# Opening of a hybrid layer kernel in another order, with the left-over projections beside VectorE's first sums

## The chip, the cores and the metric

The kernel runs on one core of one Trainium2 chip. The metric is the device time of one execution in microseconds (us), lower being better. "Faster" and "slower" are said of the median over runs of the same program.

## The reference

One decoder layer over 512 tokens of width 1024, all in float32. Two groups of heads read the same input, their outputs are joined and projected, then follows a residual with layer norm, then a feed-forward by retrieval (PEER) with a second residual and layer norm.

```python
proj = x @ w_in            # q_gla, k_gla, v_gla, g_gla, a_gla, q_sb, k_sb, v_sb
# gated linear attention, chunks of 64 tokens, 4 heads
log_a = log_sigmoid(a @ w_gla_gate + b_gla_gate) / 16
b = cumsum(log_a)                                    # within a chunk
o = mask(q*exp(b) @ (k*exp(-b)).T) @ v + q*exp(b) @ state
state = state * exp(b_last) + (k * exp(b_last - b)).T @ v
o_gla = rms_norm(o) * silu(g)
# stick-breaking attention, blocks of 128 queries, 8 heads
z = q @ k.T / 8
w = exp(log_sigmoid(z) + sum of log_sigmoid(-z) over the keys between), s < t
o_sb = rms_norm(w @ v)
x1 = layer_norm(2**0.25 * x + concat(o_gla, o_sb) @ w_out)
# PEER: 8 heads, top 16 of 128 keys on each side, top 16 of the 256 sums
idx, gate = top16(...), softmax(...)
out = sum over 8*16 experts e of gate_e * gelu(u_e . x1) * v_e
y = layer_norm(2**0.25 * x1 + out)
```

## The kernel before

**Stages.** The 512 tokens are four blocks of 128. Ahead of the expert rows stands an *opening*: the input projection for all four blocks (25 tiles) and the whole of block 0's attention, its output projection ("mix"), layer norm and the routing of its first head. Then come 64 *ticks* per block, two expert rows each. Block b+1's attention and routing steps are spread over block b's ticks.

**A projection tile** (`project`, L521) is 8 products over 128 input channels into one PSUM bank, and each float32 product is two matmul instructions: 16 per tile, dealt out as four *quarters* of 4, `("p", (i, q))`, and then a copy out of the bank by ScalarE, `("ev", i)`. Tiles alternate between banks 0 and 1, so a tile waits for the copy of the tile before last. The list `TILES` (L72) gives the order: qs and ks (queries and keys of stick-breaking), vs of block 0, qk (queries and keys of linear attention), a, vg and gg of block 0, and then nine *left-over* tiles, vg, gg and vs for blocks 1 to 3.

**The order of the work** is one hand-written list, `PLAN`, that `opening()` (L106), `window()` (L208) and `make_plan()` (L242) build. Every engine walks it and issues only its own steps, so the list is the order on each engine; between engines semaphores hold. In `opening()` the function `take(n)` puts n quarters of left-over tiles between steps that would wait. Before the routing of head 0 ends, 17 quarters are placed; the other 19 follow at once, and after them the state updates for chunks 2 to 6 (`("su", c)` on TensorE, L564, and `("state", c)` on VectorE, L1025), each waiting for the one before. `linear()` (L196) places the linear attention of blocks 1 to 3 from tick 1 on, `stick()` and `finish()` that of stick-breaking up to tick 41.

**One expert row** is the u and the v vector of one expert, 2 x 1024 floats for each of 128 tokens, gathered by an indirect DMA that GpSimd issues (L514) into one of 8 slots of `ring`. VectorE forms the product sum u . x1 (`dot`, L1175), ScalarE gelu and weight (`weigh`, L935), and then one of two: TensorE adds the v vectors with a diagonal matrix of weights (`values`, L726; 4 matmuls of 128x512 per row into banks 0 and 1), or VectorE adds them to `acc` (`add`, L1184). `is_added` (L44) says which: in block 0 every eighth row from row 24 on. `add` for tick g-1 stands behind the dots and the other steps of tick g. GpSimd issues row n once row n-8 has been used (v_done or add_done), every 16th row waits for its head's routing (`routed`).

**Shared memory.** The slots of the ring also hold the input weights and x transposed during the opening. GpSimd therefore waits ahead of rows 0, 2 and 4 for the last tile that reads vg's weights, gg's weights, and vs's (the last of all):

```python
free = {0: TILE_AT["vg", NB - 1], 2: TILE_AT["gg", NB - 1], 4: TILE_AT["vs", NB - 1]}
```

`wst` holds qk's weights and the small ones first, then three slots (`piece`) for output and query weights, 1 MB each; SyncE loads piece n+3 when the step that uses piece n has been done (L455).

## Time and profile before

| | us |
|---|---|
| median of 3 runs (1669.33 to 1672.22) | 1670.67 |
| the profiled execution | 1668.21 |
| its span in the trace | 1666.2 |
| PE busy | 1389.1 (83%) |
| VectorE (DVE) busy | 1055.7 (63%) |
| ScalarE (ACT) busy | 662.9 (40%) |
| GpSimd (POOL) busy | 602.6 (36%) |

610.16 MB are moved by DMA, 366 GB/s over the span. Busy shares are means over stages that differ: the opening has almost no gathers, the ticks have little else. TensorE's matmuls are pipelined, so their starts tell more than their durations. All times are from the start of the span.

### The profile page before, as it was taken

The page shows a single profiled execution, that of the slowest core. Times are in us where ns is not written, and L with a number is a line of the kernel's source. Part 1 is how long each engine was busy: PE and PEld are TensorE (multiplying, and loading weights), DVE is VectorE, ACT ScalarE, POOL GpSimd, SP SyncE. Part 2 cuts the span into 40 slices and gives each one's busy share as a digit, 9 for nine tenths or more (in the row PEclk, how much of TensorE's full clock was granted, in tenths as well). Part 3 has the DMA queues.
Part 4 walks back from the last instruction along what each step waited for, and adds up shares of the span by engine and source line. Part 5 has one row for each costly group of instructions (what it writes and reads, how often), then busy time and mean ns, then how long its engine had stood idle before and what let it go on. Part 6 is the DMA issues. An engine that isn't in the chain of part 4 may idle for free.

```text
span 1666.2 us, 12735 instructions
## 1 busy us (share of the span) xinstructions
PE 1389.1 (83%) x3756; PEld 664.6 (40%) x3756; DVE 1055.7 (63%) x2408; ACT 662.9 (40%) x1713; POOL 602.6 (36%) x529
## 2 busy tenths in 40 slices
PE   8999979898877889988877788898677788788775
PEld 3444445453333344443333334453333343343322
DVE  0003247776766777776777677677877776677654
ACT  0222225763333358633332376543332333333322
POOL 0000014444344444443434433344444343443541
PEclk9999999999899899998988999999888999999999
DMA  8214359999999999999999999899999999999995
GB/s 284 109 58 144 127 189 390 385 415 414 412 411 414 416 421 415 409 416 412 411 417 416 416 415 382 334 404 417 411 413 416 416 408 416 415 422 422 416 423 216
DMA packets 122934, 610.16 MB, mean 366 GB/s; under 512 B 11617, under 2 KB 44401, under 8 KB 57201
## 3 DMA queue, kind: packets, MB, share of 16 engines
q0 software_dynamic: 73728, 536.90, 78.5%
q1 hardware_dynamic: 49136, 72.44, 12.4%
q8 instruction: 30, 0.49, 0.1%
q14 instruction: 40, 0.32, 0.0%
HBM read 607.21 MB, written 2.10 MB: 366 GB/s over the span
## 4 chain that ended last, share of the span: by engine, by line
PE 42%; DMA 37%; DVE 8%; ACT 7%; issue 3%; POOL 3%; SPq 0%; DVEq 0%; POOLq 0%; ACTq 0%
DMA ring<-in_experts_dram,idx 36%; PE bank L740 23%; PE bank L536 5%; PE bank L539 4%; DVE ring L1181 4%; POOL ring L514 3%; PE bank L708 3%; PE bank L682 2%; ACT small L945 1%; ACT diag L951 1%; PE bank L590 1%; PE bank L619 1%; ACT L941 1%; PE bank L603 1%; ACT L834 1%
## 5 line engine op out<-in xcount | busy, mean ns | idle before, releaser
L740 PE MATMUL bank<-ring,diag 128*128 128x512 f32 x1856 | 923.7, 645 | 252.0 <-ACT diag L951 242.9
L514 POOL DMA_INDIRECT ring<-in_experts_dram,idx x512 | 599.7, 1171 | 1033.5 <-PE bank L740 672.9
L740 PEld LDWEIGHTS bank<-ring,diag 128*128 128x128 f32 x1856 | 363.8, 204 | 740.0 <-issue 384.1
L1181 DVE CUSTOM_DVE_ANT_0 ring<-ring,linear_sb 128x1024 f32<-128x1024 f32 x256 | 311.4, 1222 | 199.8 <-DMA ring<-in_experts_dram,idx 199.1
L1181 DVE CUSTOM_DVE_ANT_0 ring<-ring,x_first 128x1024 f32<-128x1024 f32 x256 | 309.9, 1222 | 161.7 <-DMA ring<-in_experts_dram,idx 160.7
L941 ACT ACTIVATE small<-small 128x2 f32<-128x2 f32 x256 | 51.9, 203 | 671.1 <-DVE small L1181 670.0
L951 ACT ACTIVATE diag<-ident,small 128x128 f32<-128x128 f32 x464 | 163.6, 395 | 8.4
L945 ACT ACTIVATE small<-small 128x1 f32<-128x1 f32 x512 | 122.8, 287 | 8.4
L708 PE MATMUL bank<-wst,x1T 128*128 128x256 f32 x512 | 117.6, 383 | 0.5 <-DVE rt L1117 0.5
L708 PEld LDWEIGHTS bank<-wst,x1T 128*128 128x128 f32 x512 | 98.0, 192 | 26.3 <-issue 13.2
L941 ACT ACT_TABLE_LOAD x67 | 86.0, 1283 | 1.2
L539 PE MATMUL bank<-ring 128*128 128x512 f32 x192 | 84.6, 594 | 0.0
L1044 DVE SCALAR_TENSOR_TENSOR sp_sb<-bank,sp_sb 128x512 f32<-128x512 f32 x20 | 13.7, 687 | 80.4 <-ACT sp_sb L839 80.4
L536 PE MATMUL bank<-ring 128*128 128x512 f32 x128 | 57.6, 614 | 6.5 <-DMA ring<-in_w_in_dram 6.5
L1194 DVE SCALAR_TENSOR_TENSOR acc<-ring,small,acc 128x1024 f32<-128x1024 f32 x48 | 61.1, 1274 | 1.6 <-DVE small L1171 1.5
L539 PEld LDWEIGHTS bank<-ring 128*128 128x128 f32 x192 | 35.8, 190 | 43.6 <-issue 43.6
L1181 DVE DVE_READ_ACCUMULATOR2_ANT small<- 128x1 f32 x512 | 42.1, 82 | 0.0
L536 PEld LDWEIGHTS bank<-ring 128*128 128x128 f32 x128 | 25.2, 198 | 38.1 <-issue 31.6
L1125 DVE MAX8 small<-rt 128x8 f32<-128x128 f32 (+1 forms) x96 | 32.6, 339 | 3.3
L925 ACT ACT_TABLE_LOAD x26 | 33.4, 1283 | 0.5
L1120 DVE MAX8 small<-rt 128x8 f32<-128x128 f32 (+1 forms) x96 | 32.2, 335 | 1.2
L834 ACT ACT_TABLE_LOAD x20 | 25.7, 1283 | 17.0 <-PE bank L593 9.5
(157 smaller groups left out, 929.3 us busy)
## 6 DMA issues: line engine op xcount, KB each, us to landing
wst<-in_w_query_dram SPq DMA_DIRECT2D x32, 1024.0 KB, 25.1
wst<-in_w_out_dram SPq DMA_DIRECT2D x16, 1024.0 KB, 11.5
ring<-in_w_in_dram SPq DMA_DIRECT2D x4, 2048.0 KB, 11.8
ring<-in_experts_dram,idx POOLq DMA_INDIRECT x512, 12.8
ring<-in_xT_dram SPq DMA_DIRECT2D x4, 512.0 KB, 6.8
ring<-in_w_in_dram SPq DMA_DIRECT2D x4, 512.0 KB, 7.7
wst<-in_w_in_dram SPq DMA_DIRECT2D x1, 2048.0 KB, 19.9
out_dram<-acc SPq DMA_DIRECT2D x4, 512.0 KB, 8.7
```

The source lines that it names most:

```text
L514: g.indirect_dma_start(rows[s], None, experts, bass.IndirectOffsetOnAxis(ap=idx[:, col:col + 1], axis=0)).then_inc(landed[s], 16)
L536: mm = t.matmul(bk[:], w_buf[g][:, k, j * P:(j + 1) * P], xT_sb[:, k, :], start=k == 0, stop=k == KC - 1)
L539: mm = t.matmul(bk[:], xT_sb[:, k, j * P:(j + 1) * P], w_buf[g][:, k, :], start=k == 0, stop=k == KC - 1)
L708: mm = t.matmul(bank[ROUTE_BANK][:, 0:QW], x1T[:, k, :], wq[:, k, :], start=k == 0, stop=k == KC - 1)
L740: mm = t.matmul(bank[n][:], diag[:, s, :], rows[s][:, D + n * 512:D + (n + 1) * 512], start=i == 0, stop=i == SLOTS - 1, skip_group_check= ...
L834: act.preload_act_table_set("natural_log_exp_and_others")
L925: a.activation(eb, best, ACT.Exp, bias=nbest, accum_out=esum).then_inc(gexp, 1)
L941: st(a.activation(acts[:, s0:s0 + GROUP], dots[:, s0:s0 + GROUP], ACT.Gelu))
L945: ins = a.activation(wts[:, s:s + 1], acts[:, s:s + 1], ACT.Copy, scale=gates[:, col:col + 1])
L951: a.activation(diag[:, s, :], ident[:], ACT.Copy, scale=wts[:, s:s + 1]).then_inc(diag_done, 1)
L1181: ins = v.tensor_tensor_reduce(u, u, x_sb[b % 2], 1.0, 0.0, ALU.mult, ALU.add, dots[:, s:s + 1])
L1194: v.scalar_tensor_tensor(out=acc[:], in0=rows[s][:, D:2 * D], scalar=wts[:, s:s + 1], in1=acc[:], op0=ALU.mult, op1=ALU.add).then_inc(add_ ...
```

## The change

The opening's order is turned round: qk, a, vg and gg of block 0 are projected first, linear attention of block 0 runs between the tiles of qs and ks, and vs of block 0 comes last, with stick-breaking behind it. State updates for chunks 2 to 6 follow the vg tile that they need (`fill`). Behind the routing of head 0 the list of left-over quarters is not emptied: 15 of 36 are placed in the opening, 2 beside head 1's routing, 8 in tick 0 and 11 in tick 1. The first `EARLY` = 12 rows of block 0 are added by VectorE, so banks 0 and 1 stay with the projections until tick 6, where TensorE waits for all copies. Linear attention of blocks 1 to 3 starts four ticks later (`a = 5 + ...`); stick-breaking then has ticks 16 to 41 and not 12 to 41. Some banks, buffers and waits trade places to fit: qk's weights are the head of the load, ks takes its place in `wst`, vs takes that of qs in the ring. `free` on GpSimd is as before. The diff, with the old body of `opening()` left out where it stands above:

```diff
@@ -38,11 +38,14 @@
+EARLY = 12
 ADDED = {0: (3,), 1: (3,), 2: (1, 5), 3: ()}
+    if b == 0 and i < EARLY:
+        return True
     return 24 <= i < SLOTS - 8 and i % 8 in ADDED[b]
@@ -69,8 +72,8 @@
-TILES = ([("qs", "w", j) for j in range(4)] + [("ks", "w", j) for j in range(4)] + [("vs", "x", 0)] +
-         [("qk", "w", j) for j in range(4)] + [("a", "a", 0), ("vg", "x", 0), ("gg", "x", 0)] +
+TILES = ([("qk", "w", j) for j in range(4)] + [("a", "a", 0), ("vg", "x", 0), ("gg", "x", 0)] +
+         [("qs", "w", j) for j in range(4)] + [("ks", "w", j) for j in range(4)] + [("vs", "x", 0)] +
          [("vg", "x", b) for b in range(1, NB)] + [("gg", "x", b) for b in range(1, NB)] +
@@ -86,9 +89,9 @@
 TURN_BANK = {0: 6, 1: 7, 2: 7, 3: 7}
-MIX_BANKS = {0: (4, 5), 1: (3, 4), 2: (3, 4), 3: (3, 4)}
-X1T_BANKS = {0: (6, 7), 1: (5, 7), 2: (5, 7), 3: (5, 7)}
-MIX_ORDER = {0: (2, 3, 0, 1), 1: (0, 1, 2, 3), 2: (0, 1, 2, 3), 3: (0, 1, 2, 3)}
+MIX_BANKS = {0: (2, 3), 1: (3, 4), 2: (3, 4), 3: (3, 4)}
+X1T_BANKS = {0: (4, 5), 1: (5, 7), 2: (5, 7), 3: (5, 7)}
+MIX_ORDER = {0: (0, 1, 2, 3), 1: (0, 1, 2, 3), 2: (0, 1, 2, 3), 3: (0, 1, 2, 3)}
 ROUTE_BANK = 2
@@ -109,56 +112,51 @@
         fill += tile_steps(i)
-
-    def tiles(g):
-        for i, tile in enumerate(TILES[:TILE_AT["vg", 1]]):
-            if tile[0] == g:
-                yield tile_steps(i)
+        if TILES[i][0] == "vg":
+            c = 2 * TILES[i][2]
+            fill += [("su", c), ("state", c)]
+            if c + 1 < 7:
+                fill += [("su", c + 1), ("state", c + 1)]
+
+    def tile(g, j):
+        return tile_steps(TILE_AT[g, j])
             plan.append(fill.pop(0))
-            if fill and fill[0][0] == "ev":
+            while fill and fill[0][0] != "p":
                 plan.append(fill.pop(0))
...
+    plan += tile("a", 0) + tile("vg", 0)
+    plan += [("u", 0), ("decay_log", 0), ("cumulate", 0)]
+    plan += tile("gg", 0)
+    plan += [("decay_exp", 0), ("decayed", 0)]
+    plan += tile("qs", 0)
+    plan += [("kst", 0), ("copy_kst", 0), ("att", 0), ("mask_att", 0)]
+    plan += tile("qs", 1)
+    plan += [("su", 0), ("state", 0), ("gla_out", 0), ("copy_gla", 0), ("squares", (0, 0)), ("roots", (0, 0)),
+             ("gate", (0, 0))]
+    plan += tile("qs", 2) + [("su", 1), ("state", 1)] + tile("qs", 3)
+    plan += [("turn", (0, 0)), ("copy_oT", (0, 0))]
+    plan += tile("ks", 0) + [("mix", (0, 0))] + tile("ks", 1) + tile("ks", 2) + tile("ks", 3)
+    vs0 = tile("vs", 0)
+    plan += vs0[:1] + [("z", 0), ("z", 1), ("log", 0), ("sp", 0), ("log", 1), ("sp", 1)]
+    plan += vs0[1:] + [("sums", 0), ("sums", 1), ("w", 0), ("w", 1), ("mix", (0, 1)), ("av", (0, 0)), ("av", (0, 1)),
+                       ("copy_sb", 0), ("squares", (0, 1)), ("roots", (0, 1)), ("gate", (0, 1))]
+    take(4)
+    plan += [("turn", (0, 1)), ("copy_oT", (0, 1))]
     take(1)
...
+    plan += [("mix", (0, 2)), ("mix", (0, 3)), ("residual", 0), ("variance", 0), ("root", 0), ("normalise", 0)]
     take(4)
...
+    plan += [("turn_x1", 0), ("copy_x1T", 0)]
     take(1)
         plan.append((step, (0, 0)))
-        if step in ("copy_q", "copy_qT", "copy_scores"):
-            take(2)
-    while fill:
-        take(1)
-    for c in range(2, 7):
-        plan.extend([("su", c), ("state", c)])
-    return plan
+        if step in ("copy_q", "copy_qT"):
+            take(1)
+    take(3)
+    return plan, fill
@@ -197,7 +195,7 @@
     for b in range(1, NB):
-        a = 1 + 3 * (b - 1)
+        a = 5 + 3 * (b - 1)
         out += [(a, ("att", b)), (a + 1, ("mask_att", b)), (a + 2, ("gla_out", b)), (a + 3, ("copy_gla", b)),
@@ -241,7 +239,19 @@
     wins = [window(b) for b in range(NB)]
-    plan = opening() + [step for _, step in wins[0][1]]
+    plan, rest = opening()
+
+    def left_over(into, parts):
+        while rest and (parts or rest[0][0] != "p"):
+            parts -= rest[0][0] == "p"
+            into.append(rest.pop(0))
+
+    for _, step in wins[0][1]:
+        plan.append(step)
+        if step[0] in ("copy_q", "copy_qT"):
+            left_over(plan, 1)
+    left_over(wins[0][0][0], 8)
+    left_over(wins[0][0][1], len(rest))
     for b in range(1, NB):
@@ -319,12 +329,12 @@
         xT_sb = ring[:, 12288:16384].rearrange("p (k t) -> p k t", k=KC)
-        w_buf = {"qs": w_view(ring[:, 0:4096]), "ks": w_view(ring[:, 4096:8192]), "vs": w_view(ring[:, 8192:12288]),
-                 "qk": w_view(wst[:, 0:4096]), "vg": w_view(ring[:, 0:4096]), "gg": w_view(ring[:, 4096:8192])}
+        w_buf = {"qk": w_view(wst[:, 0:4096]), "vg": w_view(ring[:, 0:4096]), "gg": w_view(ring[:, 4096:8192]),
+                 "qs": w_view(ring[:, 8192:12288]), "ks": w_view(wst[:, 0:4096]), "vs": w_view(ring[:, 8192:12288])}
         wa = wst[:, 4096:4096 + KC * RANK].rearrange("p (k n) -> p k n", k=KC)
         rows = [ring[:, i * 2 * D:(i + 1) * 2 * D] for i in range(RING)]
-        piece = [wst[:, i * PIECE:(i + 1) * PIECE] for i in range(WST)]
+        piece = [wst[:, i * PIECE:(i + 1) * PIECE] for i in (2, 0, 1)]
...
@@ -430,24 +440,24 @@
                 sp_eng.dma_start(xT_sb[:, ks, :], xT_v[:, ks, :]).then_inc(head_in[i], 16)
-                sp_eng.dma_start(w_buf["qs"][:, ks, :], w_v[:, ks, C_QS:C_QS + 512]).then_inc(head_in[i], 16)
-            for g in ("ks", "vs", "qk"):
-                load_w(g)
+                sp_eng.dma_start(w_buf["qk"][:, ks, :], w_v[:, ks, C_QK:C_QK + 512]).then_inc(head_in[i], 16)
             with nc.allow_non_contiguous_dma(reason="16 columns, and gains by channel"):
             sp_eng.dma_start(bg[:], b_gate).then_inc(bg_in, 16)
+            for g in ("vg", "gg", "qs"):
+                load_w(g)
             sp_eng.wait_ge(proj_done, 4)
-            load_w("vg")
+            load_w("ks")
             sp_eng.dma_start(keys[:], keysT).then_inc(keys_in, 16)
             sp_eng.dma_start(x_sb[0], x_v[0]).then_inc(x_in[0], 16)
-            sp_eng.wait_ge(proj_done, 8)
-            load_w("gg")
-            sp_eng.wait_ge(proj_done, TILE_AT["qk", 3] + 1)
+            sp_eng.wait_ge(u_ready, 2)
             load_piece(0)
+            sp_eng.wait_ge(proj_done, TILE_AT["qs", 3] + 1)
+            load_w("vs")
+            sp_eng.wait_ge(proj_done, TILE_AT["ks", 3] + 1)
             load_piece(1)
-            sp_eng.wait_ge(u_ready, 2)
             load_piece(2)
@@ -545,7 +555,6 @@
                 pe.wait_ge(ev_done, TILE_AT["a", 0] + 1)
-                pe.wait_ge(oT_copied, ORD["copy_oT", (0, 1)])
...
@@ -671,7 +679,10 @@
                 if q == MIX_ORDER[b][0]:
-                    pe.wait_ge(w_exp, TILE1[b, 1] + 1)
+                    if b:
+                        pe.wait_ge(w_exp, TILE1[b, 1] + 1)
+                    else:
+                        pe.wait_ge(gla_copied, 1)
...
@@ -725,11 +736,10 @@
                 b, i0 = g // TICKS, g % TICKS * GROUP
-                if i0 == 0:
-                    if b:
-                        pe.wait_ge(ffn_done, b)
-                    else:
-                        pe.wait_ge(ev_done, len(TILES))
+                if b and i0 == 0:
+                    pe.wait_ge(ffn_done, b)
+                if not b and i0 == EARLY:
+                    pe.wait_ge(ev_done, len(TILES))
                 for i in range(i0, i0 + GROUP):
@@ -738,7 +748,8 @@
                         mm = t.matmul(bank[n][:], diag[:, s, :], rows[s][:, D + n * 512:D + (n + 1) * 512],
-                                      start=i == 0, stop=i == SLOTS - 1, skip_group_check=True)
+                                      start=VALS[m] == (VALS[b * SLOTS - 1] if b else 0) + 1, stop=i == SLOTS - 1,
+                                      skip_group_check=True)
                     mm.then_inc(v_done, 1)
...
```

## Rows read from the trace of the kernel before

**Rows 1.** The page: busy tenths and GB/s in 40 slices; the queue of the gathers.

```profile
PE   8999979898877889988877788898677788788775
...
GB/s 284 109 58 144 127 189 390 385 415 414 412 411 414 416 421 415 409 416 412 411 417 416 416 415 382 334 404 417 411 413 416 416 408 416 415 422 422 416 423 216
...
q0 software_dynamic: 73728, 536.90, 78.5%
```

**Rows 2.** Windows: length, busy PE, PEld, DVE, ACT, POOL; PEclk, DMA share, GB/s.

```profile
190.00:210.00 20.00, 20.00 (x48) 8.80 (x47) 3.39 (x12) 3.48 (x6) 3.91 (x4) 1.00 0.57 210
210.00:230.00 20.00, 16.83 (x71) 9.34 (x70) 3.03 (x10) 1.19 (x2) 3.75 (x4) 0.83 0.42 161
230.00:250.00 20.00, 14.65 (x56) 8.70 (x55) 15.25 (x47) 10.37 (x24) 4.09 (x3) 1.00 0.67 233
250.00:350.00 100.00, 90.77 (x335) 48.02 (x333) 75.66 (x174) 65.93 (x148) 43.84 (x35) 0.98 0.99 391
350.00:600.00 250.00, 206.31 (x514) 97.81 (x514) 177.96 (x414) 91.50 (x272) 106.27 (x90) 0.91 1.02 415
```

**Rows 3.** The chain of waits, 180 to 232 us: start, us, what.

```profile
183.59 36.05 PE bank L539 x84
...
226.94 5.13 PE bank L708 x16
```

**Rows 4.** Timeline of GpSimd: start, us, instruction, [idle before <- releaser].

```profile
194.01 1.09 POOL L514 DMA_INDIRECT ring<-in_experts_dram,idx  x1 [190.23 <-DVEq L1173]
...
199.32 0.94 POOL L514 DMA_INDIRECT ring<-in_experts_dram,idx  x1 [2.97 <-PE bank L539]
...
219.92 0.94 POOL L514 DMA_INDIRECT ring<-in_experts_dram,idx  x1 [18.42 <-PE bank L539]
...
243.73 1.29 POOL L514 DMA_INDIRECT ring<-in_experts_dram,idx  x1 [19.14 <-PE bank L740]
...
286.67 1.92 POOL L514 DMA_INDIRECT ring<-in_experts_dram,idx  x1 [3.83 <-PE bank L740]
```

**Rows 5.** Timeline of TensorE, same columns.

```profile
120.64 1.98 PE L550 MATMUL bank<-ogT,wst 16*128 16x512 f32 x4
...
134.79 1.09 PE L559 MATMUL bank<-ident,x1T 128*128 128x128 f32 x8 [1.67 <-DVE x1T L1023]
...
155.06 7.03 PE L682 MATMUL bank<-wst,ogT 128*128 128x512 f32 x16
...
172.45 3.62 PE L708 MATMUL bank<-wst,x1T 128*128 128x256 f32 x16
...
221.03 0.65 PE L572 MATMUL bank<-linear_sb,diag 64*64 64x128 f32 x8 [0.80 <-DVE linear_sb L1036]
```

**Rows 6.** Timeline of VectorE, same columns.

```profile
168.46 1.28 DVE L1111 SCALAR_TENSOR_TENSOR x_first<-x_first,rstd,ln 128x1024 f32<-128x1024 f32 x1
183.63 0.42 DVE L1117 COPY rt<-bank 128x256 f32<-128x256 f32 x1 [13.89 <-PE bank L722]
...
193.43 0.23 DVE L1171 TENSOR_SCALAR small<-small 128x16 f32<-128x16 f32 x1
...
242.99 1.22 DVE L1181 CUSTOM_DVE_ANT_0 ring<-ring,x_first 128x1024 f32<-128x1024 f32 x1
...
257.63 0.69 DVE L1069 TENSOR_TENSOR os<-og 128x512 f32<-128x512 f32 x1 [1.27 <-ACT og L859]
```

**Rows 7.** Line 1194, the adds: ns min/median/max, first and last start.

```profile
L1194 DVE SCALAR_TENSOR_TENSOR acc<-ring,small,acc x48: 1264/1276/1285, 314.4 to 1298.2; 128x1024 f32<-128x1024 f32 x48
```

**Rows 8.** Windows in the chain of state updates, as rows 2.

```profile
222.00:224.00 2.00, 0.74 (x10) 0.56 (x12) 0.93 (x4) 0.00 (x0) 1.39 (x3) 0.76 0.77 311
224.00:226.00 2.00, 1.21 (x10) 0.84 (x12) 0.61 (x2) 0.00 (x0) 0.58 (x1) 0.50 0.96 385
```

**Rows 9.** Line 514, the gathers: what its idle time ended on, us, times.

```profile
L514 POOL DMA_INDIRECT ring<-in_experts_dram,idx x512: 932/941/1986, 194.0 to 1636.1; - x171
...
  PE bank L740: 672.9, 369
...
  DVE acc L1194: 98.6, 31
```

More of the change, by code:

```diff
@@ L121, in take @@
             plan.append(fill.pop(0))
-            if fill and fill[0][0] == "ev":
+            while fill and fill[0][0] != "p":
                 plan.append(fill.pop(0))
-    for steps in tiles("ks"):
-        plan.extend(steps)
-    for steps in tiles("vs"):
-        plan.extend(steps)
-    plan.extend([("z", 0), ("z", 1), ("log", 0), ("sp", 0), ("log", 1), ("sp", 1)])
-    qk = list(tiles("qk"))
-    plan.extend(qk[0] + [("sums", 0), ("sums", 1), ("w", 0), ("w", 1)])
-    plan.extend(qk[1] + [("av", (0, 0)), ("av", (0, 1)), ("copy_sb", 0), ("squares", (0, 1)), ("roots", (0, 1))])
@@ L133, in opening @@
-    plan.extend(qk[2] + [("gate", (0, 1))])
-    plan.extend(qk[3] + [("turn", (0, 1)), ("copy_oT", (0, 1))])
-    for g in ("a", "vg"):
-        for steps in tiles(g):
-            plan.extend(steps)
-    plan.extend([("u", 0), ("decay_log", 0), ("cumulate", 0), ("decay_exp", 0), ("decayed", 0)])
-    for steps in tiles("gg"):
-        plan.extend(steps)
-    plan.extend([("mix", (0, 2)), ("kst", 0), ("copy_kst", 0), ("att", 0), ("mask_att", 0), ("mix", (0, 3)),
-                 ("su", 0), ("state", 0)])
+    plan += tile("a", 0) + tile("vg", 0)
@@ L143, in opening @@
+    plan += tile("ks", 0) + [("mix", (0, 0))] + tile("ks", 1) + tile("ks", 2) + tile("ks", 3)
[5 more added lines that the diff above has]
+    plan += [("turn", (0, 1)), ("copy_oT", (0, 1))]
     take(1)
-    plan.extend([("gla_out", 0), ("copy_gla", 0), ("squares", (0, 0)), ("roots", (0, 0)), ("gate", (0, 0)),
-                 ("su", 1), ("state", 1)])
+    plan += [("mix", (0, 2)), ("mix", (0, 3)), ("residual", 0), ("variance", 0), ("root", 0), ("normalise", 0)]
@@ L146, in opening @@
     take(4)
-    plan.extend([("turn", (0, 0)), ("copy_oT", (0, 0))])
-    take(1)
-    plan.extend([("mix", (0, 0)), ("mix", (0, 1)), ("residual", 0), ("variance", 0), ("root", 0), ("normalise", 0)])
-    take(4)
-    plan.extend([("turn_x1", 0), ("copy_x1T", 0)])
+    plan += [("turn_x1", 0), ("copy_x1T", 0)]
     take(1)
@@ L154, in opening @@
         plan.append((step, (0, 0)))
-        if step in ("copy_q", "copy_qT", "copy_scores"):
-            take(2)
-    while fill:
-        take(1)
-    for c in range(2, 7):
-        plan.extend([("su", c), ("state", c)])
-    return plan
+        if step in ("copy_q", "copy_qT"):
+            take(1)
+    take(3)
+    return plan, fill
 def stick(b, t):
@@ L376, in hybrid_layer @@
         head_in = [sem(f"head_in{i}") for i in range(PARTS)]
-        w_in_sem = {g: sem(f"w_in_{g}") for g in ("ks", "vs", "qk", "vg", "gg")}
+        w_in_sem = {g: sem(f"w_in_{g}") for g in ("vg", "gg", "qs", "ks", "vs")}
         wa_in, ln1_in, ln2_in, keys_in, gT_in, bg_in = (
@@ L610, in values_out @@
                     pe.wait_ge(ev_done, TILE_AT["vs", b] + 1)
+                    pe.wait_ge(oT_copied, 1)
                     if b:
@@ L690, in turn_x1 @@
                 if b == 0:
-                    pe.wait_ge(st_ready, 2)
+                    pe.wait_ge(w_exp, 2)
                 for k in range(KC):
@@ L829, in softplus_log @@
                     act.wait_ge(zc_ready, TILE1[b, par] + 1)
+                if n == 0:
+                    act.wait_ge(go_ready, 1)
                 if n == 2:
@@ L866, in copy_sb @@
                     act.wait_ge(turned, ORD["turn", (b - 1, 1)])
-                    act.wait_ge(ms_ready, ORD["squares", (NB - 1, 0)])
+                act.wait_ge(ms_ready, ORD["squares", (NB - 1 if b else 0, 0)])
                 a.activation(os_[:], bank[AV_BANK][:], ACT.Copy).then_inc(sb_copied, 1)
@@ L1060, in squares @@
                     dve.wait_ge(sb_copied, b + 1)
-                    if b:
-                        dve.wait_ge(turned, ORD["turn", (NB - 1, 0)])
+                    dve.wait_ge(turned, ORD["turn", (NB - 1 if b else 0, 0)])
                 else:
                     dve.wait_ge(gla_copied, b + 1)
-                    dve.wait_ge(turned, ORD["turn", (0, 1)])
+                    if b:
+                        dve.wait_ge(turned, ORD["turn", (0, 1)])
                 heads, width = ((GH, GDV), (SH, SD))[i]
```

8 lines of the change are left out of this document (2 added, 6 removed).

## The prediction

> **What bounds the kernel now.** I read the page's slices first, then the chain of waits, then GpSimd's timeline with windows over the transfers. The page says that the expert rows make 537 MB of the traffic, and that the GB/s row is low for six slices and flat at 410 to 420 for nearly all of the rest [rows 1]. One expert row is 536.9 MB / 512 = 1.049 MB, and at the 415 GB/s of 350 to 600 us it takes 2.53 us [rows 2]. So from about 350 us on the transfers set the time, and the change can only pay by how many bytes have moved by then.
>
> Before that TensorE is the bound: it is busy for 9 tenths or more in the second to fifth slice [rows 1], and the chain lies on its projections, the last 36 us of them without a gap [rows 3]. The gathers show what this costs. Rows 0 and 1 are issued at 194.0 us, row 2 at 199.3 (gg weights done with), row 4 only at 219.9 (all tiles projected), and row 8 at 243.7, when the first row's values matmuls are through [rows 4]. The transfers carry 210, 161 and 233 GB/s in the three windows from 190 to 250 us, then 391 from 250 to 350 and 415 after it [rows 2]. Counted in transfer time, 250 to 350 us is short of full by 100 x (415 - 391) / 415 = 5.8 us. That, and what is idle before 250, is all that can be won.
>
> **The change part by part.** The sum is made against the profiled execution (1668.2 us, span 1666.2). The median is 1670.7; I carry the difference over to it.
>
> *Order of the projections.* Same 25 tiles at 16 x 36.05 / 84 = 6.87 us [rows 3], same four quarters first; nothing is removed from TensorE here. The stall ahead of the key transposes, 1.67 us [rows 5], mostly goes: from the decay matmuls (120.6) to the transposes (134.8) ScalarE and VectorE take 14.2 us, and beside them now lie those matmuls, gg0 and qs0, 14.8 us. gg0's copy and its table load now stand on ScalarE within that stretch, so part of a micro-second may be left. Put at -1.3 us; ends -1.7 and 0. A new one comes at gla_out(0), which follows state(0) at once with no quarter between: 0.8 us, like the wait in the state chain [rows 5]. The z tiles need ks3's copy, covered by one quarter of vs0; the other three lie beside the logs, where a whole tile lay: up to 1.7 us open, taken as 0. SP's order moves too: vg, gg and qs follow the head at once; ks waits for proj_done 4 and is needed 56 us later; vs waits for qs3 and is needed after five tiles' time (31 us); piece 1 and 2 wait for ks3, with vs0, z and sums (13 us) ahead of the first use. At 6 to 12 us each these loads stay hidden, and without that cover each would cost its own few us. ln1 is issued some 40 us ahead of its use. I take nothing for all of them.
>
> *State updates between the tiles.* Before, the five updates come after vs3 as a chain from 219.6 to 226.9 (7.3 us). Now each pair stands right behind its vg tile. Each tile's first update waits for ScalarE's copy (0.6 us and the handover, 0.75), each second one for VectorE (0.8 us), and the update su5 for the normalisation, which stands ahead of state4 on VectorE and ends 7.7 us after the mixes (162.1 to 169.7 [rows 5, 6]), of which three quarters, a copy and an update cover 6.5; with the handovers 1.9 us. Sum 3 x 0.75 + 0.8 + 1.9 = 5.0 us of stall, against 3.2 before. They now stand ahead of the routing: +1.8 us.
>
> *When row 0 can start.* Twelve quarters instead of fifteen stand ahead of scores(0,0): -3 x 1.72 = -5.2 us. Five updates come in: +3.2 work, +5.0 stall. Decay and gla_out: -0.5. Turn_x1's own wait of 0.8 is taken up in it: -0.8. Net +1.7; the copy of the scores moves from 183.6 [rows 6] to some 185, and rows 0 and 1 are issued near 195.5 instead of 194.0. So nothing starts earlier.
>
> *When the ring is whole.* Work ahead of the end of vs3 is all that stood before 219.6 plus the updates (3.2) and the queries of heads 1 and 2 with their transposes and scores (3.45 x 2 + 0.7 = 7.6), less 2.5 of old stalls, plus 6.5 of new ones (5.0, 0.8, and 0.5 to 0.7 where query(0,2) waits for the scores' copy): 219.6 + 3.2 + 7.6 - 2.5 + 6.5 = 234.4 us. A walk tile by tile comes to 233.0. Row 2 is issued at gg3's end, three tiles earlier, near 213.
>
> *The first twelve rows on VectorE.* Rows 4 to 9 are then issued in one go: rows 0 and 1 have long been added. In place of 243.7 row 8 goes at about 240. TensorE is rid of 12 x 4 x 0.43 = 20.6 us of values matmuls. VectorE takes 12 adds at 1.27 us = 15.3 [rows 7]. An added row is given back only after the next pair's dots: its slot waits for landing + 5.1 + 2.3 + 1.3 to 2.6.
>
> *Sum in transfer time.* Before, by 250 us: (210 + 161 + 233) x 20 us = 12.08 MB. After: rows 0 to 3 (4.19 MB), two query pieces (2.10) and full rate from 236.6 (234.4 and 2.2 from issue to rate, an estimate: the window to 230 holds 3.2 MB of the rows issued from 219.9, which is 7.8 us at full rate) to 250: 5.56 MB. Sum 11.85 MB, 0.6 us behind. From 250 to 350 TensorE has 20 us less to do, but VectorE comes close to the transfers: ticks 2 to 8 hold 14 dots of 1.22 (17.1 us), 10 adds (12.7), one route's worth (183.6 to 193.7, 10.0) and one block's squares (1.4) [rows 6], 41.2 us, against 14 x 2.53 + 2.5 for a query piece = 37.9. The ring's slack (20.2 less 10 held, less 5 to land, an estimate) covers the 3.3. I put the shortfall at 3.3 instead of 5.8, so 2.5 won; ends 0 and 5.8. The planner's linear steps begin 4 ticks later, and stick-breaking for block 1 has 25 ticks instead of 29, the same work: 0, ends 0 and +2. Total: +0.6 - 2.5 = -1.9, so 1670.7 - 1.9 = 1668.8 us.
>
> **Clock.** TensorE waits in short pieces in the state chain, and its clock goes from 2.4 to 1.2 GHz (PEclk 0.76, then 0.50); the query there takes 5.13 us and not 3.45 [rows 3, 5, 8]. In ticks 2 to 5 of the changed kernel it has two small steps in some 25 us, so the first values may meet the low clock: up to 3.4 us late, behind rows that are in flight. The Trainium skill ("TensorE: Matmul & The Clock Gate", HAM oscillation) says the same of waits: they send the clock to half; by it the low clock would be certain and not only possible. The price stays that of the rows.
>
> **GpSimd's issue.** Issues take 0.94 us when VectorE is idle and up to 1.99 in the worst case [rows 4, 9]. The Trainium skill ("SBUF — State Buffer", Who interferes with whom) has it that a VectorE instruction with two SBUF inputs holds off a GpSimd instruction that reads SBUF until it ends. An add is one, so by that rule an issue could come 1.3 us later in each of one and a half turns of the ring, and the sum would be 2 us more, 1670.8. The spread of the issues fits it, but does not single out the adds.
>
> **Rivals.** *B, the freed TensorE counts in full:* the low rate between 250 and 350 came from values matmuls in the queue behind linear steps (369 issues waited for them, 1.8 us each [rows 9]), so the rate is full from 236 us: 5.8 + 1.4 (opening as in the walk) - 0.6 = 6.6, 1664.1 us. For it: TensorE is busy 90.8 of 100 us there [rows 2]. Against: the later half of that stretch also has ScalarE's table loads and keeps them. *C, VectorE becomes the bound, slower:* place: ticks 2 to 8. Where an add released the slot GpSimd waited 3.2 us each (98.6 / 31), against 1.8 for values [rows 9]; over one and a half turns of the ring +2.1; the 3.3 above uncovered; the low clock +3.4; nothing recovered; 0.6 behind, less some 3 of slack: 1670.7 + 6.4 = 1677.1. It decides once VectorE has no idle time between 240 and 285 us and transfers run below 380 GB/s there. *D, a stall in the opening that I missed* moves vs3 and everything by its length; a load that comes late would be such a one; it joins C's side, 1674 and up.
>
> **Numbers.** A (as forecast) 0.45, own range 1666 to 1672; B 0.29; C 0.18; D 0.08. What a measurement tells from no change is 0.2%, 3.3 us: 1667.4 to 1674.0. Faster: B and the low end of A, 0.38. Slower: C and most of D, 0.21. Same 0.41. Range 1662.5 to 1677.
>
> The banks that trade places are free at their new users' times in this order, and the wait of the adds on ScalarE's weights (tick 0's at 215, after gg3's copy) ends before row 4 may go; both cost nothing.
>
> **What would show it.** Row 0 near 195, row 2 near 213, row 4 near 234, row 8 near 240, row 24 at 280 to 284 (286.7 before). The window 230 to 250 at about 270 GB/s; 250 to 350 at 400. If row 4 goes out before 228 the stalls were overrated and B is right; if the window 250 to 290 falls below 380 GB/s with VectorE full, C is.

## The result and the profile after

The changed kernel is slower: 1681.18 us median over 7 runs (1676.26 to 1685.47) against 1670.67 (1669.33 to 1672.22). The ratio is 1.0059, 95% interval 1.0041 to 1.0076: some 10 us. The profiled execution took 1680.63 us, its span 1678.7. The forecast was 1668.8 and no change, with 1677 as the end of the range.

Windows of the changed kernel (columns as in [rows 2]: length, busy time of PE, PEld, DVE, ACT and POOL, then the granted clock of TensorE, DMA share and GB/s):

```profile
190.00:210.00 20.00, 19.48 (x66) 11.90 (x65) 14.54 (x52) 4.48 (x8) 2.03 (x2) 1.00 0.59 211
210.00:230.00 20.00, 20.00 (x48) 8.93 (x47) 5.78 (x10) 5.16 (x11) 1.86 (x2) 1.00 0.29 105
230.00:250.00 20.00, 8.51 (x24) 4.23 (x24) 5.12 (x11) 4.18 (x10) 6.18 (x6) 0.76 0.57 218
250.00:350.00 100.00, 70.21 (x264) 37.48 (x262) 84.22 (x181) 42.71 (x117) 45.09 (x34) 0.84 0.96 378
350.00:600.00 250.00, 203.85 (x529) 97.42 (x530) 173.09 (x394) 102.71 (x279) 105.71 (x89) 0.94 1.01 411
...
250.00:270.00 20.00, 0.87 (x8) 0.57 (x6) 19.15 (x28) 2.05 (x9) 13.74 (x8) 0.50 0.98 376
270.00:290.00 20.00, 17.92 (x66) 10.01 (x67) 18.69 (x50) 7.13 (x23) 9.40 (x7) 0.80 0.99 384
```

Read against [rows 2]: the transfers lose 56 and 15 GB/s in the two windows from 210 us, 3.4 us of transfer time by 250. Then they run at 378 and not 391, which is 3.1 us more by 350, and at 411 and not 415 up to 600, another 2.4. TensorE, 90.8 of 100 us busy before, is at 70.2, and between 250 and 270 us it does next to nothing, at half clock. VectorE took its place: 19.15 and 18.69 of 20 us.

GpSimd's timeline in the changed kernel, rows 0, 2, 4, 8, 10, 11 and 24 of the gather:

```profile
197.64 1.09 POOL L524 DMA_INDIRECT ring<-in_experts_dram,idx  x1 [193.86 <-PE bank L549]
...
216.45 0.93 POOL L524 DMA_INDIRECT ring<-in_experts_dram,idx  x1 [16.48 <-PE bank L549]
...
237.05 0.93 POOL L524 DMA_INDIRECT ring<-in_experts_dram,idx  x1 [18.43 <-PE bank L549]
...
242.01 0.93 POOL L524 DMA_INDIRECT ring<-in_experts_dram,idx  x1 [0.31 <-issue]
...
250.72 1.95 POOL L524 DMA_INDIRECT ring<-in_experts_dram,idx  x1 [5.97 <-DVE acc L1205]
252.98 1.98 POOL L524 DMA_INDIRECT ring<-in_experts_dram,idx  x1 [0.30 <-issue]
...
291.59 0.94 POOL L524 DMA_INDIRECT ring<-in_experts_dram,idx  x1 [5.08 <-PE bank L750]
```

Against [rows 4], row 0 comes 3.6 us later, row 4 17.1 us, row 8 1.7 us sooner and row 24 4.9 us later. Row 10 waited 6 us for its slot, which an add gives back, and its issue takes twice the time of [rows 4]'s shortest. Row by row the lag then is 2.5 us at row 28, 10.6 at row 64 and 11.5 at row 511. The low value at 28 flatters: the 1.5 MB that follow linear attention (x and the second layer norm's gains, 3.8 us of transfers) now come behind row 28.

That wait is not yet a matter of how long adds last. VectorE in the changed kernel, and then row 10 in the run `narrow` (below), whose adds last 0.29 us:

```profile
242.72 1.22 DVE L1192 CUSTOM_DVE_ANT_0 ring<-ring,x_first 128x1024 f32<-128x1024 f32 x1 [13.46 <-DMA ring<-in_experts_dram,idx]
...
245.97 1.23 DVE L1192 CUSTOM_DVE_ANT_0 ring<-ring,x_first 128x1024 f32<-128x1024 f32 x1 [2.02 <-DMA ring<-in_experts_dram,idx]
...
249.18 2.69 DVE L1205 SCALAR_TENSOR_TENSOR acc<-ring,small,acc 128x1024 f32<-128x1024 f32 x2
```

```profile
248.98 0.94 POOL L524 DMA_INDIRECT ring<-in_experts_dram,idx  x1 [5.13 <-DVE acc L1206]
```

Rows 2 and 3 had long landed, but their adds stand behind the dots of rows 4 and 5, and VectorE stood idle for 13.5 and 2.0 us until those two had landed. Only from 246 us on is it busy without a break (one gap of 0.24 us until 281.7).

TensorE in the changed kernel:

```profile
151.64 0.65 PE L581 MATMUL bank<-linear_sb,diag 64*64 64x128 f32 x8 [0.73 <-issue]
...
171.23 0.65 PE L581 MATMUL bank<-linear_sb,diag 64*64 64x128 f32 x8 [1.79 <-DVE linear_sb L1048]
171.82 3.37 PE L549 MATMUL bank<-ring 128*128 128x512 f32 x4
...
248.49 1.22 PE L733 MATMUL bank<-keys,rt 128*128 128x128 f32 x4 [11.49 <-ACT rt L932]
...
272.08 6.65 PE L750 MATMUL bank<-ring,diag 128*128 128x512 f32 x8 [21.21 <-ACT diag L963]
...
281.60 3.70 PE L750 MATMUL bank<-ring,diag 128*128 128x512 f32 x8
```

The waits of the woven updates (the state updates now standing between the tiles) are there at the sizes forecast (0.73, 1.79), but behind the second the quarter of a tile takes 3.37 us and not 1.88: for some 3.4 us the granted clock is at the lower of its two levels. The first two rows of values take 6.65 us and not 3.70.

### The profile page after: what moved, and what is told of

Same layout as the page of the kernel before. It is cut to its first block, busy times and chain, and to the rows that moved or that the text cites. A ratio compares the mean times of both kernels' runs of the same rounds, so it can differ in the third digit from the quotient of the medians.

```text
span 1678.7 us, 12652 instructions
## 1 busy us (share of the span) xinstructions
PE 1369.8 (82%) x3708; PEld 655.7 (39%) x3708; DVE 1070.3 (64%) x2420; ACT 652.0 (39%) x1696; POOL 602.1 (36%) x529
## 4 chain that ended last, share of the span: by engine, by line
PE 43%; DMA 37%; DVE 8%; ACT 7%; issue 3%; POOL 2%; SPq 0%; DVEq 0%; POOLq 0%; ACTq 0%
DMA ring<-in_experts_dram,idx 37%; PE bank L750 22%; PE bank L546 5%; PE bank L549 5%; DVE ring L1192 4%; PE bank L719 3%; PE bank L693 2%; POOL ring L524 2%; ACT small L957 1%; DVE acc L1205 1%; ACT diag L963 1%; ACT L953 1%; PE bank L599 1%; PE bank L629 1%; PE bank L612 1%
## 5 line engine op out<-in xcount | busy, mean ns | idle before, releaser
L750 PE MATMUL bank<-ring,diag 128*128 128x512 f32 x1808 | 902.7, 646 | 272.4 <-ACT diag L963 263.1
L750 PEld LDWEIGHTS bank<-ring,diag 128*128 128x128 f32 x1808 | 355.2, 205 | 750.3 <-issue 392.0
L963 ACT ACTIVATE diag<-ident,small 128x128 f32<-128x128 f32 x452 | 159.4, 395 | 8.2
L549 PE MATMUL bank<-ring 128*128 128x512 f32 x192 | 86.6, 602 | 0.0
L1205 DVE SCALAR_TENSOR_TENSOR acc<-ring,small,acc 128x1024 f32<-128x1024 f32 x60 | 76.5, 1275 | 2.5 <-DVE small L1182 1.7
L546 PE MATMUL bank<-ring,wst 128*128 128x512 f32 x128 | 58.2, 616 | 6.5 <-DMA wst<-in_w_in_dram 6.5
L549 PEld LDWEIGHTS bank<-ring 128*128 128x128 f32 x192 | 36.1, 192 | 42.5 <-issue 42.3
L546 PEld LDWEIGHTS bank<-ring,wst 128*128 128x128 f32 x128 | 25.1, 198 | 37.8 <-issue 31.3
## 6 DMA issues: line engine op xcount, KB each, us to landing
ring<-in_w_in_dram SPq DMA_DIRECT2D x4, 2048.0 KB, 10.6
```

The source lines that it names most:

```text
L546: mm = t.matmul(bk[:], w_buf[g][:, k, j * P:(j + 1) * P], xT_sb[:, k, :], start=k == 0, stop=k == KC - 1)
L549: mm = t.matmul(bk[:], xT_sb[:, k, j * P:(j + 1) * P], w_buf[g][:, k, :], start=k == 0, stop=k == KC - 1)
L750: mm = t.matmul(bank[n][:], diag[:, s, :], rows[s][:, D + n * 512:D + (n + 1) * 512], start=VALS[m] == (VALS[b * SLOTS - 1] if b else 0) + ...
L963: a.activation(diag[:, s, :], ident[:], ACT.Copy, scale=wts[:, s:s + 1]).then_inc(diag_done, 1)
L1205: v.scalar_tensor_tensor(out=acc[:], in0=rows[s][:, D:2 * D], scalar=wts[:, s:s + 1], in1=acc[:], op0=ALU.mult, op1=ALU.add).then_inc(add_ ...
```

## The experiments

Three things could cost the 10 us, by the first traces: (1) VectorE holds ticks 2 to 8, so the adds cost; (2) the waits woven into the opening delay everything; (3) the later linear attention costs where it meets other steps. The rival: that one cause, the late end of the projections, carries through and the rest is queueing. Ratios below are to the kernel before on the same chip, with their 95% intervals; 0.1% is 1.7 us. Times that a text gives for single rows or windows are those of one profiled execution.

**Single edits to the changed kernel**

```diff
-    return 24 <= i < SLOTS - 8 and i % 8 in ADDED[b]
+    return (24 if b else 32) <= i < SLOTS - 8 and i % 8 in ADDED[b]
```

> The changed kernel, but block 0's regular rows on VectorE begin at row 35 and not at row 27 (is_added from row 32 on). Theory 1 (collision): with linear attention of blocks 1 to 3 four ticks later, its last squares and the add of row 27 meet in tick 14, the add comes after the stall, row 35 is issued at 325.7 instead of 318.2 and 4 us of transfers are lost between 310 and 330 us; without that add the window 310 to 330 goes from 311 to over 380 GB/s and the median from 1681 to about 1677. Theory 2 (the opening and the slow first ticks cost it all, the dip is only a queue that had to come somewhere): the dip stays or moves by a few ticks, and the median stays at 1679 to 1682.

1.0054 (1.0041 to 1.0067), 1678.8 us. The window of 310 to 330 us rose from 311 to 354 GB/s, not to 380. The collision is real in the trace but worth some 0.8 us by the ratio, not told from nothing.

```diff
-EARLY = 12
+EARLY = 4
```

> The changed kernel with EARLY = 4: VectorE adds rows 0 to 3 alone, TensorE takes the rows from 4 on as soon as the copies of the tiles are done (237 us). If VectorE is what holds ticks 2 to 6 (19 of 20 us busy from 250 to 290) then slots come free sooner, 250 to 290 us runs at over 395 GB/s instead of 380, and TensorE's clock does not fall: -2 to -3 us, 1678 to 1679. If the adds cost nothing and only the late end of the projections counts, 1681 as before.

1.0034 (1.0021 to 1.0048), 1675.9 us. TensorE now has 17.0 and 20.0 us of work in the two windows, and the transfers run at 393 and 419 GB/s. Rows 4 to 11 on VectorE cost some 4 us; the two intervals just overlap here, but with spread updates the same edit (`early4_spread` against `new_spread`, below) gives 7.8 us with intervals far apart.

```diff
-        a = 5 + 3 * (b - 1)
+        a = 1 + 3 * (b - 1)
```

> The changed kernel with linear attention of blocks 1 to 3 back in tick 1 (stick-breaking again over 29 ticks). Row by row the changed kernel is 2.5 us behind the one before at row 28 and 10.6 at row 64. Theory A (the later start crowds stick-breaking into 25 ticks and costs some 5 to 8 us between rows 36 and 64): at row 64 it is 4 to 6 us behind, median 1675 to 1677. Theory B (the loss there is the delay of the opening and the adds coming through): 10 us behind at row 64, median 1680 to 1682, or more, since the linear steps now fall into ticks in which VectorE has the adds.

1.0042 (1.0029 to 1.0055), 1677.6 us; 7.5 us behind at row 64, not 10.6. The direction fits theory 3, but the two intervals overlap; four more pairs below bear on it.

The spread updates (`new_spread`): instead of standing right behind their vg tile, su and state of chunk c stand behind quarter n of the left-over list.

```diff
-        if TILES[i][0] == "vg":
...
+    for c, n in ((2, 4), (3, 5), (4, 8), (5, 9), (6, 12)):
+        at = [k for k, step in enumerate(fill) if step[0] == "p"][n] + 1
+        fill[at:at] = [("su", c), ("state", c)]
```

> The changed kernel with its five woven state updates set at least one quarter away from the copy or state that they wait for. Their 5 us of waits and the piece at the low clock go: scores(0,0) 4 to 5 us earlier, vs3 ends near 231 instead of 237, row 4 at 231.5. If the end of the projections sets all that follows, the median falls by 5 to 6 us to 1675; if VectorE in ticks 2 to 8 does, by less than 3.

1.0034 (1.0021 to 1.0047), 1676.9 us. Row 0 is issued 4.3 us sooner and row 4 3.5. Of the waits among the updates (4.8 us in the changed kernel) 0.7 us is left. The low clock is not gone but elsewhere: in this execution it lies at 78 to 86 us, behind the linear attention of block 0. Spreading was worth 4 us, about what the waits amount to.

**Single edits to the kernel before**

> The kernel before with one edit: linear attention of blocks 1 to 3 starts in tick 5 and not tick 1. Theory 1 (collision of the later linear steps with the first regular add, and stick-breaking in 25 ticks) gives +4 to +6 us, 1675 to 1677, with a dip in the transfers near tick 14 to 17. Theory 2 (all lost ahead of 250 us and in the adds) gives 1669 to 1672.

(edit: `a = 5 + 3 * (b - 1)`.) 1.0010 (1.0000 to 1.0019), 1671.5 us, and no loss of the size that theory 1 of that text named.

> The kernel before with one edit: the five state updates, a chain of 7.3 us with 3.2 us of waits behind the last left-over tile, stand two quarters apart between the last left-over tiles. The chain's waits go and the query behind it runs at the high clock (3.45 and not 5.13 us), so head 1's query ends 5 us earlier, near 227 instead of 232, row 8 is issued near 239 instead of 243.7, and if idle transfers ahead of 250 us are what the end depends on the median falls by 4 to 5 us to 1666. If something later sets the pace (the dots of tick 0 wait for the routing on VectorE, and the transfers catch up by 350 us), 1669 to 1671.

(edit: the five updates two quarters apart, from quarter 22 of the left-over list on.) 0.9981 (0.9971 to 0.9990), 1668.4 us: faster than the kernel before. It was 3.5 us ahead from row 8 to 28; about 3 us of it remain over the runs.

> The kernel before with its first twelve rows added by VectorE and nothing else changed (all projections still ahead of tick 0). Price of the adds: VectorE has the adds and the dots and linear attention in ticks 0 to 6, TensorE idles. If VectorE holds the ring there: +4 to +6 us, 1675 to 1677. If an added row costs no more than a row on TensorE: 1669 to 1672.

(edit: `EARLY = 12`, with the start flag and the wait for the copies moved to row 12.) 1.0070 (1.0057 to 1.0083), 1681.8 us, above what was expected. The adds alone cost more than the whole change. Its windows:

```profile
250.00:270.00 20.00, 7.83 (x36) 5.06 (x36) 19.08 (x34) 6.07 (x16) 11.58 (x6) 0.50 0.85 311
270.00:290.00 20.00, 15.34 (x51) 7.89 (x52) 18.86 (x41) 6.66 (x22) 12.18 (x9) 0.67 0.83 313
```

VectorE is full, the transfers stand at three quarters of their rate (before: 17.38 and 14.24 us, 369 and 410 GB/s), TensorE idles at a low clock. Here linear attention falls into the same ticks; in the changed kernel it does not, and these two windows run at 376 and 384 GB/s. The later start evens that out later: `lin_tick1` has 354 and 335 GB/s in them, but 385 over 250 to 350 us against the changed kernel's 378.

**The opening alone, and what the moved tiles bring**

```diff
-EARLY = 12
+EARLY = 0
-        a = 5 + 3 * (b - 1)
+        a = 1 + 3 * (b - 1)
-    take(3)
+    take(len(fill))
```

> The changed kernel's opening alone: its order and its woven state updates, but every left-over tile projected ahead of tick 0, EARLY = 0, and linear attention from tick 1. By the stalls read in the trace of the changed kernel (four waits of 0.7, two of 0.8 and 1.8, and a piece at the low clock of 1.9, against the chain of 7.3 us with 3.2 of waits and a query at the low clock before) the opening itself costs -1 to +2 us: 1669.5 to 1672.5. If the order of the opening is where the 10 us are, 1677 or more.

1.0009 (0.9997 to 1.0021), 1672.8 us: as expected.

> The changed kernel's opening order with all tiles projected ahead of tick 0, EARLY = 0, linear attention from tick 1, and the five updates spread. Against the same without spreading (1672.8) the 5 us of waits and the low clock go; if they are on the path to the first values, 1667 to 1669, below the kernel before and near the old order with spread updates (1668.4). If they are hidden, 1672 to 1673.

0.9982 (0.9969 to 0.9996), 1666.2 us. Row 0 is issued at 191.0, row 4 at 222.9 and row 8 at 237.7 us (before: 194.0, 219.9, 243.7). The waits were on the path here too, 4.5 us between the two ratios. And the ratio is that of `old_spread` (0.9981): with the updates spread, no gain of the new order of the projections over the old one is to be seen.

> The changed kernel with every tile projected ahead of tick 0 and linear attention from tick 1, but the twelve adds kept: what is missing against lin_tick1 is only that left-over tiles run in ticks 0 and 1. If the parts add up (opening +2 us, adds alone +11 in the old order), 1683 to 1684, and the moved tiles are worth 5 to 6 us, the gain that the change was about. If they are worth nothing: 1677 to 1678, as lin_tick1.

(edit to `new_order_full`: EARLY stays 12.) 1.0066 (1.0053 to 1.0078), 1681.5 us. Against `lin_tick1` (1.0042) the moved tiles are worth 4 us, though the two intervals just touch; in this kernel that gain is only to be had with adds, as the tiles hold banks 0 and 1. The adds cost 9.5 us in this order (1.0066 less 1.0009). The window of 250 to 350 us without them (`new_order_full`) and with them (`new_full_early12`):

```profile
250.00:350.00 100.00, 91.90 (x322) 47.37 (x321) 75.22 (x174) 62.95 (x144) 41.42 (x35) 0.97 0.98 389
```

```profile
250.00:350.00 100.00, 77.52 (x263) 41.60 (x264) 85.83 (x183) 55.44 (x131) 44.98 (x33) 0.81 0.93 370
```

**How the adds cost**

```diff
+                        wd = 8 if b == 0 and i < EARLY else D
-                        v.scalar_tensor_tensor(out=acc[:], in0=rows[s][:, D:2 * D], ...
+                        v.scalar_tensor_tensor(out=acc[:, 0:wd], in0=rows[s][:, D:D + wd], ...
```

> The changed kernel in which each of the first twelve adds on VectorE covers 8 columns and not 1024 (the sum of those rows is left out but for 8 columns), so that it takes 0.1 us in place of 1.27 while its place in the queue, its waits and the slot that it frees stay. Theory 1 (VectorE's time: dots, adds and routing fill 19 of 20 us): ticks 2 to 6 run at the pace of the transfers, 250 to 290 us at over 400 GB/s, 4 to 6 us less than 1681. Theory 2 (the place: an add stands behind the next pair's dots and steps, and so a slot comes free one tick late whatever the add costs): less than 2 us less, 1679 to 1681.

> The changed kernel with the first twelve adds directly behind their own pair's weights, ahead of the next pair's dots, so that VectorE waits some 1.5 us for ScalarE in each of six ticks but slots come free a pair of dots and its steps earlier. Theory 1 (VectorE's time): worse, 1682 to 1686. Theory 2 (the place in the queue): better, 1677 to 1679.

(edit of `add_soon`: in ticks 0 to 5 `("add", g)` stands right behind the weights of tick g.) `narrow` came to 1.0051 (1.0037 to 1.0064), 1678.4 us, `add_soon` to 1.0073 (1.0060 to 1.0087), 1682.6 us. Windows of `narrow`:

```profile
250.00:270.00 20.00, 2.35 (x5) 1.16 (x4) 14.76 (x40) 3.43 (x14) 8.16 (x8) 0.50 1.01 424
270.00:290.00 20.00, 20.00 (x74) 10.77 (x74) 17.08 (x45) 9.71 (x29) 7.21 (x8) 0.91 1.01 418
```

With adds 8 columns wide (0.29 us each) the same plan has a full rate in these windows (424 and 418 GB/s, against 376 and 384), though in the first of them TensorE idles and stands at the low clock as before. So in these 40 us of the trace it is VectorE's time that holds the transfers back, and neither the low clock nor the late values matmuls. `add_soon` is no cure: its rows 10 and 11 are issued some 7 and 8 us sooner than the changed kernel's, row 20 only 2, and its time is not shorter (1.0073 against 1.0059, intervals that overlap). An earlier place in VectorE's queue doesn't make the queue shorter.

One thing doesn't close. In the profiled executions `narrow` is 7 us ahead of the changed kernel at row 20 and 4.5 at row 64, but over all runs its ratio is only 0.0008 lower, 1.3 us (2.8 between the medians), with intervals that overlap; its profiled execution was its fastest. Of the 9.5 us that the adds cost, their width so carries some 1.3 over the runs, and the intervals leave room for up to 5. Whether the rest lies in what narrow adds keep (their place, TensorE idle until 270 us, the first values late) no run tells.

The rule on two SBUF inputs was tried by itself (a PSUM bank as second operand, in two halves of 512 columns; the running sum is left out):

```diff
+                        if b == 0 and i < EARLY:
+                            for h in range(2):
+                                ins = v.scalar_tensor_tensor(out=acc[:, h * 512:(h + 1) * 512],
+                                                             in0=rows[s][:, D + h * 512:D + (h + 1) * 512],
+                                                             scalar=wts[:, s:s + 1], in1=bank[5][:], ...
```

> The changed kernel in which each of the first twelve adds takes its second operand from a PSUM bank and not from acc, in two halves of 512 columns (the running sum over those rows is left out). VectorE's time stays about the same (near 1.4 us a row against 1.28), but the adds have one SBUF input. If the two SBUF inputs of the adds are what lengthens GpSimd's issues (median 1.73 us from 240 to 290 us, against 1.09 before), the median issue there falls to 1.3 or less and the time by 1 to 2 us; if VectorE's being busy at all does it, or the dots do, the issues stay above 1.5 us and the time at 1681.

1.0063 (1.0042 to 1.0085), 1681.3 us. The gather's issues between 240 and 290 us, as count: shortest/median/longest in ns, of the changed kernel and of `add_psum`:

```profile
L524 POOL DMA_INDIRECT ring<-in_experts_dram,idx x18: 933/1732/1982, 239.5 to 285.6; - x18
```

```profile
L524 POOL DMA_INDIRECT ring<-in_experts_dram,idx x17: 932/937/1674, 240.1 to 285.3; - x17
```

The median issue falls from 1732 to 937 ns when the second operand of the adds comes from PSUM; each add is also split in two, but half as long a hold would still leave the median above the shortest issue, and it doesn't. The Trainium skill ("SBUF — State Buffer", Who interferes with whom) has it that a VectorE instruction with two SBUF inputs contends with a GpSimd instruction that reads SBUF. The trace agrees with it. But VectorE is as busy (19.16 and 19.42 us in the two windows) and the time does not move: GpSimd waits for slots there, 20.9 us in place of 13.2. The longer issue is real and costs nothing that these runs can tell.

**What is left: crowding, and linear attention's tick**

```diff
-        stretch = (X1T_AT - 2 - t) / (t2 - t)
+        x1t_at = X1T_AT if b else X1T_AT + 4
+        stretch = (x1t_at - 2 - t) / (t2 - t)
```

> The changed kernel, but block 1's stick-breaking and mixes may run to tick 45 and not 41 (the turn of x1 for block 1 in tick 47), so that they have 29 ticks again while linear attention stays at tick 5. Crowding theory: the 3 us between this start and the old one are the same work in 25 ticks; they go, the dip from 370 to 390 us (368 GB/s) with them, and the median is 1677 to 1679. Rival: what counts is that all of linear attention stands later, next to the regular adds and after ticks in which TensorE was idle; then 1680 to 1682.

1.0059 (1.0042 to 1.0076), 1681.7 us, just the changed kernel's: 25 ticks instead of 29 for the same work cost nothing.

> The changed kernel with EARLY = 4 and spread updates. If the two gains seen apart (5 us for EARLY = 4, 4 us for the spread) come from different stretches they add up: 1671 to 1672, no slower than the kernel before. If both only move the time at which the ring fills and the end is set later, 1675 to 1676.

(edit: `EARLY = 4` and the spread updates together.) 0.9987 (0.9974 to 0.9999), 1669.0 us. The two edits alone took off 0.25 points each, together 0.72: each counts fully only when the other limit is gone too, though the intervals leave room for plain addition.

> EARLY = 4, spread updates, and linear attention from tick 1. If the start in tick 5 costs 3 us whatever stands before, 1666. If TensorE is short of time in ticks 2 to 8 once it takes the rows from 4 on, the linear steps held it up there and it stays at 1669 or goes to 1672.

> As the one before with linear attention from tick 3. Between the two: 1667 to 1668 if the price grows with the start, equal to tick 5's 1669 if it does not.

(edits: `a = 1 + 3 * (b - 1)` and `a = 3 + 3 * (b - 1)`.) 0.9985 (0.9975 to 0.9996) and 0.9996 (0.9985 to 1.0008): the intervals of all three ticks overlap.

> The best order so far (new opening, spread updates, all tiles ahead of tick 0, no early adds; 1666 to 1668) with linear attention from tick 5. If a start in tick 5 costs nearly 3 us as between the changed kernel and lin_tick1: 1669 to 1671. If that difference was mostly the spread of the runs, or only comes with the adds: 1666 to 1668.

(edit to `new_spread_full`: `a = 5 + 3 * (b - 1)`.) 0.9973 (0.9959 to 0.9986), 1668.1 us. Its windows:

```profile
250.00:270.00 20.00, 19.41 (x71) 9.23 (x70) 13.52 (x35) 5.91 (x22) 10.59 (x10) 1.00 1.01 420
270.00:290.00 20.00, 19.96 (x80) 10.93 (x79) 15.91 (x36) 8.03 (x23) 6.38 (x7) 1.00 1.02 421
```

TensorE full, VectorE with a quarter of its time free, and the transfers at 420 GB/s. This version has the lowest ratio, some 4.5 us under the kernel before: the new order of the projections, no early adds, updates spread, linear attention from tick 5. But its interval overlaps those of `new_spread_full`, `early4_spread` and `old_spread`, which is the kernel before with one edit (0.9981). What all four share is the spreading, and no run shows a gain of the new order beyond it.

## Where the 10 us went

Steps between measured ratios, from the kernel before to the changed one. The sum comes out by construction; what each step is worth holds for this order of the steps:

| step | ratios | us |
|---|---|---|
| new order of projections and updates, nothing else | 1 to 1.0009 | +1.5 |
| rows 0 to 11 summed on VectorE | 1.0009 to 1.0066 | +9.5 |
| left-over tiles moved behind the gather's start | 1.0066 to 1.0042 | -4.0 |
| linear attention from tick 5 | 1.0042 to 1.0059 | +2.8 |
| sum | | +9.8 |

The first step can't be told from nothing (0.9997 to 1.0021), and the last step's two intervals overlap. In three other pairs the same edit gave +1.7 (`old_lin_tick5`, interval from 0), +0.3 (`early4_spread` against `early4_spread_lin1`) and -1.5 us (`new_spread_full_lin5` against `new_spread_full`). So no price of its own is shown; whether it has one beside the adds stays open. The woven updates' waits lie inside the first step: spreading them gave 4.2 us with the adds and 4.5 without. The kernel before has such waits too, in its chain of 7.3 us, and spreading gave 3.2 us there, so that of the new order's waits only some 1.2 us are a loss against it.

## Why the prediction was wrong

- *Sum in transfer time, 250 to 350 us: VectorE's excess and the ring's slack.* This is the step that failed. The prediction counted 41.2 us of work for VectorE against 37.9 us of transfers, said that the ring's slack covers the 3.3, put the stretch's shortfall at 3.3 instead of 5.8 all the same (it shows no step from the one to the other) and so won 2.5 us. The stretch ran at 378 GB/s, a shortfall of 8.9 us, 3.1 more than before. The adds cost 9.5 us (11.7 in the old order). The slack was an estimate that took the ring as full. At 250 us there was none: rows 10 and 11 had no slot, as the adds of rows 2 and 3 stood behind the dots of rows 4 and 5, which had just landed. From 246 us on VectorE was busy without a break, and the windows' 376 and 384 GB/s against 424 and 418 in `narrow` show that there its excess was paid in idle transfers. Slack alone was not what was missing, as `add_soon`, which has it, is no faster. How much of the 9.5 us is VectorE's time over all runs stays open, as said of `narrow`.
- *Rival C* named that place and that sign: VectorE without idle time (19.15 and 18.69 of 20 us), transfers under 380 GB/s (376; the next window, at 384, is just over the mark). Its condition was met from 246 us on; its price of 6.4 us was too small. The low clock that it counts in did come: granted clock 0.50 from 250 to 270 us, TensorE busy for 0.87 of 20. The Trainium skill ("TensorE: Matmul & The Clock Gate", HAM oscillation) says that waits send the clock to half, and the trace agrees here. But its 3.4 us were misplaced: `narrow` has that clock and full transfers.
- *Rival B*, the freed TensorE counts in full: wrong. With the same rows taken off TensorE and nothing else changed (`new_full_early12` against `new_order_full`) the time rose by 9.5 us. The 4 us of the moved tiles are another gain, for which banks 0 and 1 had to be bought with the adds.
- *State updates between the tiles.* The waits had the sizes forecast (three of 0.73, one of 0.79, one of 1.79; sum 4.8 for 5.0), and so had their weight: spreading them brings 4.2 to 4.5 us in the new order and 3.2 in the old one, a net of some 1.2 for the forecast 1.8. What the prediction lacked is a stretch at the low clock in the opening; it looked for that in ticks 2 to 5 only. The changed kernel:

```profile
172.00:174.00 2.00, 2.00 (x3) 0.79 (x4) 0.53 (x2) 0.00 (x0) 0.00 (x0) 0.57 0.06 12
174.00:176.00 2.00, 2.00 (x9) 1.25 (x8) 0.00 (x0) 0.00 (x0) 0.00 (x0) 0.58 0.00 0
```

  And `narrow`, which has the same opening:

```profile
80.00:82.00 2.00, 2.00 (x3) 0.67 (x2) 1.55 (x3) 0.33 (x2) 0.00 (x0) 0.50 0.00 0
...
172.00:174.00 2.00, 1.78 (x11) 1.12 (x12) 0.68 (x3) 0.00 (x0) 0.00 (x0) 1.00 0.03 8
```

  In the changed kernel's execution a quarter and the transposes behind it take 1.7 us longer. `narrow` has the same waits of 0.73 and 1.79 at 170 and 172 us, and the clock stays up; there it falls at 78 us, behind linear attention. Of ten profiled executions with this opening four have the low clock near 172 us and six at 78 us, one of these at 156 us too. It moves from one execution to the next, so it is no fixed price of the updates' waits.
- *When the ring is whole.* Row 4, issued at vs3's end, went out at 237.05 and not at 234.4. Of these 2.6 us 1.7 are the low clock; the rest is spread over terms too small to assign. The prediction also counts the decay matmuls beside the key transposes as about 1 us (14.8 less two tiles) where [rows 5] has 1.98; that only helps the cover. The gain at the key transposes came as told (their wait is gone), and gla_out's new one was 0.64 for 0.8.
- *Row 0 at 195.5, row 2 at 213, row 8 at 240, row 24 at 280 to 284*: measured 197.6, 216.5, 242.0, 291.6. The first three carry the 2 to 3.5 us of the opening; the last carries the adds. The window 230 to 250 moved 218 GB/s, not 270: by 250 us the deficit was 3.4 us and not 0.6.
- *GpSimd's issue*, 2 us by the rule: the lengthening came, the 2 us did not.
- *Rival D*, a stall that was missed: the opening's low clock is of that kind, at 1.7 us, and on the slower side.
- *SP's order, the banks, 25 ticks for stick-breaking:* at nothing, and nothing was found; of these only the ticks were tried by themselves. *Linear steps 4 ticks later:* at 0, not settled.

## What to carry to other kernels

Before work is moved to an engine that gives back the slots of a ring, add up that engine's whole work over the turns in question and compare it with the transfers. Where it comes out longer, don't set slack against it unless a trace shows slots in hand at that moment; here there were none. Twelve rows' adds, to free 20.6 us of TensorE, cost 9.5 us and brought 4. Moving five small updates away from the operations that they wait for brought 3 to 4.5 us in three pairs of kernels and cost nothing. And before a low-clock stretch in a trace is put down to the wait ahead of it, look whether another execution of the same steps has it in the same place.
